# Layer 1's modulation as row sums in the first FFN, two convolution taps as diagonal matmuls

**Profiler page.** One profiled execution on the slowest core, in us unless ns is written; L12 is line 12 of the kernel. 1 busy time (PEld: TensorE's weight loads), 2 busy tenths in 40 slices (PEclk: granted clock), 3 DMA queues, 4 the chain that ended last, 5 costly groups with the idle time before them and its releaser, 6 DMA issues.

```text
span 1664.5 us, 25807 instructions
## 1 busy us (share of the span) xinstructions
PE 1645.6 (99%) x10126; PEld 1437.0 (86%) x10126; DVE 956.1 (57%) x1498; ACT 675.9 (41%) x1015; POOL 174.3 (10%) x190
## 2 busy tenths in 40 slices
PE   8999989999999999999999999999999999999998
PEld 6777758998888888888899999999999888888888
DVE  6999987753433332234358665756566754543445
ACT  4656667632323222223354433324145533332334
POOL 1488841000000000000000000000000000000001
PEclk9999999999999999999999999999999999999999
DMA  9666642121222112212113120212112223232321
GB/s 384 233 236 246 252 190 79 62 86 38 73 70 72 54 63 65 67 59 69 45 52 94 63 76 33 83 51 70 57 59 78 97 88 117 89 100 89 101 88 52
DMA packets 40729, 165.74 MB, mean 100 GB/s; under 512 B 5089, under 2 KB 6369, under 8 KB 34497
## 3 DMA queue, kind: packets, MB, share of 16 engines
q1 hardware_dynamic: 38384, 151.55, 26.5%
q0 software_dynamic: 2256, 12.98, 2.2%
HBM read 162.41 MB, written 2.10 MB: 99 GB/s over the span
## 4 chain that ended last, share of the span: by engine, by line
PE 78%; DVE 5%; ACT 2%; issue 0%; DVEq 0%; ACTq 0%
PE ps L663 78%; DVE rstd L1637 1%; DVE H_lo L1672 1%; DVE w_lo L1631 1%; DVE tmp L1660 1%; DVE sq L1660 0%; DVE rstd L1648 0%; ACT sq L1230 0%; DVE X L1995 0%; ACT tmp L1230 0%; ACT H_hi L1221 0%; DVE H_lo L1670 0%; ACT tmp L1358 0%; DVE conv L2108 0%; PE ps L1076 0%
## 5 line engine op out<-in xcount | busy, mean ns | idle before, releaser
L663 PE MATMUL ps<-H_hi,w_hi 128*128 128x512 f32 (+1 forms) x1712 | 582.9, 340 | 4.0 <-DVE H_lo L1670 2.7
L663 PE MATMUL ps<-H_lo,w_hi 128*128 128x512 f32 (+1 forms) x1712 | 578.4, 338 | 0.0
L663 PE MATMUL ps<-H_hi,w_lo 128*128 128x512 f32 (+1 forms) x1712 | 577.9, 338 | 0.0
L663 PEld LDWEIGHTS ps<-H_hi,w_hi 128*128 128x128 f32 x1712 | 324.6, 190 | 57.2 <-issue 19.1
L663 PEld LDWEIGHTS ps<-H_hi,w_lo 128*128 128x128 f32 x1712 | 324.5, 190 | 35.1
L663 PEld LDWEIGHTS ps<-H_lo,w_hi 128*128 128x128 f32 x1712 | 324.8, 190 | 34.4
L1631 DVE TENSOR_TENSOR w_lo<-w_raw,w_hi 128x1024 fp32r<-128x1024 f32 x208 | 255.2, 1239 | 107.8 <-ACT w_hi L1183 74.8
L663 PE MATMUL ps<-mid_hi,w_hi 128*128 128x512 f32 (+1 forms) x592 | 199.4, 337 | 0.5
L663 PE MATMUL ps<-mid_lo,w_hi 128*128 128x512 f32 (+1 forms) x592 | 198.1, 335 | 0.0
L663 PE MATMUL ps<-mid_hi,w_lo 128*128 128x512 f32 (+1 forms) x592 | 198.1, 335 | 0.0
L2139 DVE SCALAR_TENSOR_TENSOR tmp<-ps,par,tmp 128x511 f32<-128x511 f32 x66 | 41.6, 657 | 231.3 <-ACT tmp L1516 155.0
(11 more groups left out here) (277 smaller groups left out, 2109.6 us busy)
## 6 DMA issues: line engine op xcount, KB each, us to landing
w_raw<-in_w_units SPq DMA_DIRECT2D x190, 512.0 KB, 3.5
ada<-in_ada_groups SPq DMA_DIRECT2D x38, 1024.0 KB, 6.4
w_raw<-in_w_units SPq DMA_DIRECT2D x16, 384.0 KB, 3.3
ada<-in_ada_groups POOLq DMA_DIRECT2D x4, 1024.0 KB, 10.5
ada_more<-in_ada_groups POOLq DMA_DIRECT2D x4, 1024.0 KB, 13.3
X<-in_x_cols SPq DMA_DIRECT2D x4, 768.0 KB, 7.5
w_raw<-in_w_units POOLq DMA_DIRECT2D x2, 512.0 KB, 14.2
ada_half<-in_ada_groups POOLq DMA_DIRECT2D x1, 1024.0 KB, 19.3
```

The costliest lines, as they stand in the source:

```text
L663: return nc.tensor.matmul(o, a, b, start=first, stop=last, skip_group_check=True)
```

**Timings so far.**

| what | us |
|---|---|
| median of runs | 1667.96 |
| profiled execution: its own time | 1666.32 |
| profiled execution: its span | 1664.5 |
| PE busy over the span | 1645.6 (99%) |
| DVE busy over the span | 956.1 (57%) |
| ACT busy over the span | 675.9 (41%) |
| POOL busy over the span | 174.3 (10%) |
| DVE busy, 150 to 200 us (the convolution's loop) | 49.65 of 50.00 |
| PE busy, 150 to 200 us | 50.00 of 50.00 |
| PE: 16 records of one adaptive group, its 4 transposes | 1.92, 0.60 |
| PE: from one half block of gate or value to the next (112.59 to 123.42) | 10.83 |
| DVE: distance of the starts of two neighbouring taps | 0.53 |
| DVE: one weight split, 128x1024 in SBUF (L1631, in the FFN) | 1.22 |

**Reference program.**

```python
silu_c = jax.nn.silu(c)
silu_cc = jax.nn.silu(c_ctx)
for i in range(DEPTH):
    mod_x = (silu_c @ ada_w[i] + ada_b[i])[:, None, :]      # ada_w[i]: 1024 x 6144
    mod_c = (silu_cc @ ada_w[i] + ada_b[i])[None, None, :]
    sx1, cx1, gx1, sx2, cx2, gx2 = jnp.split(mod_x, 6, axis=-1)
    sc1, cc1, gc1, sc2, cc2, gc2 = jnp.split(mod_c, 6, axis=-1)
    ...
def conv_module(h, pw1_w, pw1_b, dw_w, dw_b, ln_g, ln_b, pw2_w, pw2_b):
    z = h @ pw1_w + pw1_b
    a, g = jnp.split(z, 2, axis=-1)
    u = a * jax.nn.sigmoid(g)
    u = dwconv(u, dw_w, dw_b)
    u = jax.nn.silu(layernorm(u, ln_g, ln_b))
    return u @ pw2_w + pw2_b
```

**Modification.** Layer 1's groups leave the convolution and the layer norm. Its weights are laid out anew as 48 tiles of 128 outputs by 1024 inputs. During the first FFN, GpSimd loads these tiles (512 KB each, two buffers), and VectorE makes 64 products with a row of `silu(c)` or `silu(c_ctx)`, each reduced over its row, about three after each hidden tile of the FFN. Each convolution block keeps one group (layer 0's). The first two sum taps of blocks 0 to 6 become diagonal fp32 matmuls on TensorE, with diagonals and the bias made by ScalarE, and VectorE goes on with the other 14 from there. VectorE's FFN loop of layer 0 is unrolled. Some buffers move.

```diff
+PE_SUM = 2
+MOD_TILES = 48
+MOD_BUFS = 2
+MOD_JOBS = [(j, v) for j in range(2 * KT) for v in range(2)] + [(j, 0) for j in range(2 * KT, MOD_TILES)]
+MOD_SLOTS = FT - 1
...
 # GpSimd
+            pool.wait_ge(h_lo_ready, KT * PARTS_BEFORE[3])
+            for v in range(2):
+                pool.dma_start(silu_rows[v], c_rows[v:v + 1, :].to_broadcast([P, D])).then_inc(c_rows_in, 16)
+            for n, (j, _) in enumerate(MOD_JOBS):
+                if n >= MOD_BUFS:
+                    pool.wait_ge(mod_job, n - MOD_BUFS + 1)
+                pool.dma_start(mod_tile[:, n % MOD_BUFS, :], ada_cols[j]).then_inc(mod_tile_in[n % MOD_BUFS], 16)
...
 # TensorE
+            def first_sums(b):
+
+                pe.wait_ge(sum_diag_ready, PE_SUM * (b + 1))
+                pe.wait_ge(both_ready, b + 1)
+                for n in range(PE_SUM):
+                    m = mm(sum_acc, sum_diag[:, n, :], both_phases[:, n:n + HALF], n == 0, n == PE_SUM - 1)
+                m.then_inc(sum_seeded, 1)
+            first_sums(0)
...
-                        if h == 0:
-                            ada_transposes(4 * i + (2 * q + 3))
-                            ada_products(4 * i + (2 * q + 4))
-                    ada_transposes(4 * i + (2 * q + 4))
-                    ada_products(4 * i + (2 * q + 5))
+                    ada_transposes(2 * i + (q + 3))
+                    ada_products(2 * i + (q + 4))
+                    if not (isinstance(i, int) and b == KT - 1):
+                        first_sums(b)
...
-                    if n in (3, 5, 9):
-                        ada_transposes(21 + t)
-                    if n in (3, 5):
-                        ada_products(22 + t)
...
 # ScalarE
+            def sum_diagonals(b):
+
+                for n in range(PE_SUM):
+                    A(sum_diag[:, n, :], ident[:], ACT.Copy, scale=sum_weight(n, b)).then_inc(sum_diag_ready, 1)
...
-                products(b, range(0, 6))
-                ada_copy(2 * b + 5)
-                split_hi(2 * b + 4, (2 * b + 4) % RING)
-                products(b, range(6, 11))
+                products(b, range(0, 4))
+                if b < KT - 1:
+                    act.wait_ge(sum_seeded, b + 1)
+                    A(sum_acc, sum_acc, ACT.Identity, bias=sum_w[:, ODD_TAPS * KT + b:ODD_TAPS * KT + b + 1]) \
+                        .then_inc(sum_biased, 1)
+                if b:
+                    ada_copy(b + 4)
+                products(b, range(4, 11))
...
 # VectorE, convolution block
-                taps(b, range(0, LEAD))
-                ada_sum(4 + 2 * b, 0, 4 + b)
-                taps(b, range(LEAD, 6))
                 split_lo(2 * b + 4, (2 * b + 4) % RING)
-                taps(b, range(6, 12))
-                ada_sum(5 + 2 * b, 1, b)
-                taps(b, range(12, 14))
-                split_lo(2 * b + 5, (2 * b + 5) % RING)
-                taps(b, range(14, EVEN_TAPS))
+                even_tap(b, 0)
+                if b:
+                    ada_sum(b + 3, 0, b + 3)
+                even_tap(b, 1)
+                for j in range(PE_SUM, EVEN_TAPS):
+                    sum_tap(b, j)
+                    if j - PE_SUM + 2 < DVE_EVEN:
+                        even_tap(b, j - PE_SUM + 2)
+                    if j == EVEN_TAPS - 5:
+                        split_lo(2 * b + 5, (2 * b + 5) % RING)
...
 # VectorE, first FFN
+            def mod_jobs(slot):
+
+                for n in range(len(MOD_JOBS) * (slot - 1) // MOD_SLOTS, len(MOD_JOBS) * slot // MOD_SLOTS):
+                    j, c = MOD_JOBS[n]
+                    buf = mod_tile[:, n % MOD_BUFS, :]
+                    dve.wait_ge(silu_rows_ready, 2)
+                    dve.wait_ge(mod_tile_in[n % MOD_BUFS], 16 * (n // MOD_BUFS + 1))
+                    v.tensor_tensor_reduce(buf, buf, silu_rows[c], 1.0, 0.0, ALU.mult, ALU.add,
+                                           accum_out=mod[:, 1, j, c:c + 1]).then_inc(mod_job, 1)
...
+                            if both and f + 2 * i + q:
+                                mod_jobs(f + 2 * i + q)
...
+                        modulation(len(MOD_JOBS), 1, 0, 48, 11)
+                        dve.wait_ge(mod_ready, 14)
                         out_phase_norm(blk, s, x_at, both, 3 + 2 * layer)
```

More of the change, by code:

```diff
@@ L199, in backbone @@
             m32 = sb("m32", [P, 2, TOK], F32, ph)
+            mod_tile = sb("mod_tile", [P, MOD_BUFS, D], F32, ph)
+            ctx_row = sb("ctx_row", [P, D], F32, ph)
         with ExitStack() as ph:
+            zeta = sb("zeta", [P, HEADS, 2, CT], F32, ph)
+            lgam = sb("lgam", [P, 2 * HEADS], F32, ph)
+            ngam = sb("ngam", [P, 2 * HEADS], F32, ph)
+            lgam512 = sb("lgam512", [P, 2 * HEADS], F32, ph)
             y_hi = sb("y_hi", [P, KT, LAT], F32R, ph)
@@ L361, in backbone @@
         last_row = sem("last_row")
+        sum_diag_ready = sem("sum_diag_ready")
+        sum_seeded = sem("sum_seeded")
+        sum_biased = sem("sum_biased")
+        c_rows_in = sem("c_rows_in")
+        silu_rows_ready = sem("silu_rows_ready")
+        mod_tile_in = [sem(f"mod_tile_in{n}") for n in range(MOD_BUFS)]
+        mod_job = sem("mod_job")
         stat_sq_pool = sem("stat_sq_pool")
@@ L537, in load_group @@
             def load_group(m):
-                layer, g = (m % 2, m // 2 - 2 + (4 if m % 2 == 0 else 0)) if m < 20 else (1, m - 12)
                 for half in range(2):
                     sp.wait_ge(ada_done, 2 * m - (1 if m > 5 else 3) + half)
-                    sp.dma_start(ada[:, half], ada_groups[12 * layer + g, half]
-                                 .rearrange("p (k n) -> p k n", n=GROUP * P)).then_inc(ada_in[half], 16)
+                    sp.dma_start(ada[:, half], ada_groups[m, half].rearrange("p (k n) -> p k n", n=GROUP * P)) \
+                        .then_inc(ada_in[half], 16)
             sp.wait_ge(ada_done, 6)
@@ L550, in _ @@
                 load(2 * b + 5, (2 * b + 5) % RING)
-                for m in (2 * b + 5, 2 * b + 6):
-                    if m < 24:
-                        load_group(m)
+                if b + 5 < 12:
+                    load_group(b + 5)
             load_ffn(FFN0)
@@ L916, in pw1_body @@
                         streams = [(slot(0, 1 - h), LATS), (ps[:, 2 if h else 5, 0:CTX], CTXS)]
[L917 to L925, removed]
-                        if h == 0:
-                            ada_transposes(4 * i + (2 * q + 3))
-                            ada_products(4 * i + (2 * q + 4))
-                    ada_transposes(4 * i + (2 * q + 4))
-                    ada_products(4 * i + (2 * q + 5))
+                        unit_product(4 * i + (2 * q + h), 2 * q + h, KT, (H_hi, H_lo), streams,
+                                     first_done=value_lat_done if h else None)
+                    ada_transposes(2 * i + (q + 3))
+                    ada_products(2 * i + (q + 4))
+                    if not (isinstance(i, int) and b == KT - 1):
+                        first_sums(b)
             pw1_body(0)
-            with pe.Fori(1, KT // 2) as i:
+            with pe.Fori(1, KT // 2 - 1) as i:
                 pw1_body(i)
+            pw1_body(KT // 2 - 1)
             def last_taps(b):
@@ L1523, in pairs @@
                             A(mid_hi[:, ds(2 * i + q, 1), 0:w], m32[:, q:q + 1, 0:w], ACT.Copy).then_inc(mid_hi_ready, 1)
+                            if both and c_no == 0 and isinstance(i, int) and q == 0:
+                                act.wait_ge(c_rows_in, 16 * 2)
+                                for v in range(2):
+                                    A(silu_rows[v], silu_rows[v], ACT.Silu).then_inc(silu_rows_ready, 1)
                     if c_no == 0:
@@ L1693, in modulation @@
             def modulation(m, layer, t0, t1, at):
-                dve.wait_ge(mod_sum, m + 1)
+                if layer == 0:
+                    dve.wait_ge(mod_sum, m + 1)
+                else:
+                    dve.wait_ge(mod_job, m)
                 v.tensor_tensor(mod[:, layer, t0:t1, :], mod[:, layer, t0:t1, :],
@@ L1835, in even_tap @@
                         dve.wait_ge(conv_ready, b - 1)
-                    v.scalar_tensor_tensor(tap_even[:, b % 2, :], frm, w, even_acc, ALU.mult, ALU.add)                         .then_inc(even_ready, 1)
+                    v.scalar_tensor_tensor(tap_even[:, b % 2, :], frm, w, even_acc, ALU.mult, ALU.add) \
+                        .then_inc(even_ready, 1)
                     dve.wait_ge(even_ready, b + 1)
[L1839 to L1844, removed]
             def last_block(b):
-                made = (DVE_STEPS - 2) * b
+                made = steps_made[0]
                 at = {}
@@ L2125, in ffn @@
                 steps = 4 if both else 2
+                if both:
+                    v.memset(mod[:, 1, 2 * KT:, 1:2], 0.0)
                 for c_no, n in enumerate(CHUNKS):
@@ L2128, in pairs @@
                         for q in range(2):
-                            if not (isinstance(i, int) and q == 0):
```

(25 more changed lines are left out.)

82 lines of the change are left out of this document (34 added, 48 removed).

**Outcome.** Run time stayed within half a per cent, up by 0.38%.

The kernel with the change takes 1673.72 us (median of seven runs, 1671.65 to 1675.41); the kernel before took 1667.38 us beside it (1665.02 to 1669.21). The ratio is 1.0038, with a 95% interval of 1.0026 to 1.0049: slower by 6.3 us, where 1659.5 us, 8.5 us faster, was forecast. The profiled execution of after is its slowest (1675.41 us), so the two traces stand 9.1 us apart in span.

A forecast was written before the change was run, and what follows sets the result against it. The prediction took VectorE to pace the convolution's loop, with GpSimd next, and TensorE to bound the first FFN. It summed 7.5 + 1.5 - 0.5 = 8.5 us less, to 1659.5 us, range 1654 to 1668.

The forecast's parts named there:

- The gain that was forecast for the convolution's loop: Convolution's loop: about 1.1 us less a block, over seven blocks 7.5 us less.
- the layer norm and the second pointwise product: There TensorE loses about 7 us of groups off the path; leaving copies and reductions of ScalarE and VectorE save 1.5 us.
- the sum: Whole kernel: 7.5 + 1.5 - 0.5 = 8.5 us less, giving 1659.5 us.
- Who sets the pace of the loop: Convolution's loop: VectorE paces at 22.22 us a block; it loses near 1.35, but GpSimd's additions stop the gain at about 1.1.
- The bias: Convolution block: ScalarE's bias after its fourth product should come before VectorE wants it; no size given.
- The FFN's slot: First FFN: three row products and a load wait make VectorE's slot 16.0 us, fitting barely within TensorE's 16.61.
- The strongest way to the other side: First FFN: third load lands in 7.5 us, VectorE's slot is 19.0, time about 1710 us; chance of slower overall 0.13.
- The end of the phase: End of the first FFN's row-product phase: may cost 0.5 us.

**Why the prediction was wrong.**

**What decided.** The gain that was forecast for the convolution's loop, 7.5 us, hardly came: 0.4 us in the traces, and 1.3 to 1.4 with the same loop where the granted clock held. And the change costs in three places that were counted at next to nothing or as a gain. The kernel went from 1667.4 to 1673.7 us. The drain with which GpSimd closes the program is 5.4 us longer, and 2.2 us of that are exposed at the end; 66 small loads put into the kernel before cost 1.8 us by themselves (1667.14 to 1668.95). The four row products behind the last hidden tile hold TensorE up for 1.9 us; with the products one slot earlier the kernel took 1670.80 instead of 1673.72 us, 2.9 less (3.2, with each taken against the kernel before that ran beside it). The granted clock falls in the layer norm, where TensorE lost work that had filled its waits: from the convolution's last value to the norm's first reciprocal it is 3.0 us longer in the trace of the slowest run and 2.8 shorter again in a trace with filler matmuls. In the median time the filler brought 0.5 us by itself and 0.3 to 1.1 on top of the earlier products, neither clear of noise. So the measured times place 1.8 + 3.2 = 5.0 of the 6.3 us with the drain and the last row products; what the clock has in the rest is seen in traces alone.

Between the forecast (8.5 us less) and the two traces (9.1 us more) lie 17.6 us: 7.1 in the loop, 4.0 in the layer norm and the second pointwise product, 2.2 behind the last hidden tile, 2.2 in the drain, and 2.1 in stretches that the sum left as they were.

**Who sets the pace of the loop: half right, and the step that failed.** VectorE was indeed without a gap in the kernel before. The prediction took about 1.35 us of work a block off it and held that GpSimd, idle 1.07 us of 22.2, would stop the gain at 1.1 us. This is what failed: 7.5 us were counted for seven blocks, 0.4 came. GpSimd's idle time was not free room. It is the time in which it waits for ScalarE's first two products, and they wait for VectorE's value; and where that wait is not the last to end, VectorE's own second split waits for ScalarE, which waits for GpSimd to free a product buffer. The block is a round through three engines and not the busy time of one. After the change VectorE waits 0.93 us for GpSimd's addition to the even row, and GpSimd is still idle 1.1 to 1.2. With that one wait taken away (in a kernel that leaves out one tap) the block stayed (21.96 against 21.90 us) and a wait of 1.32 us for ScalarE's high half came up 13 us later. With the half also made before the product that waits for GpSimd the block fell to 21.33 us, with 0 to 0.44 us of idle time for GpSimd where it had 1.1 to 1.2; on top of the filler matmuls and the earlier row products this was worth 3.4 us of time (1669.71 to 1666.35). With VectorE's taps all put back, and one group a block, the kernel took 1673.45 us, the same as with two of them on TensorE (1673.72); the loop's traces differ by 0.5 us where the clock held.

**VectorE's filler was lost.** Before, VectorE began a block with sum taps, which need only its own value, while ScalarE and GpSimd made the even row. The change seeds that chain on TensorE and ScalarE, so VectorE puts the weight split first. The bias did come in time, as the prediction had it. But the split reads two tiles of SBUF and runs beside GpSimd's addition, which takes 1.52 us instead of the 0.88 to 1.04 of before, and that addition is what VectorE then waits for. The Trainium skill, page "SBUF — State Buffer", section "SBUF: two separate sides", says that such a VectorE operation and a GpSimd operation that reads SBUF lock each other out of a shared pair of ports. The trace agrees, with the 0.5 us that the addition grew: it is on record from 125.29 us, the split ends at 125.92, and the addition ends 0.89 us later, as long as an undisturbed one. No run took the split away from the addition alone.

**The layer norm and the second pointwise product.** Counted: 1.5 us less for copies and reductions. Measured: 3.0 us more from the convolution's last value to the norm's first reciprocal (30.01 against 27.03), and 0.5 back after it. The prediction noted that TensorE lost about 7 us of work there and took it to be off the path. It was off the path as work, but with it TensorE had been busy 5.00 us of 5; without it TensorE stood idle for 2.33 us and was busy 3.09, and the granted clock fell from 1.00 to 0.65. With filler matmuls in the same places the clock stayed at 1.00 there and the traced stretch took 27.2 us, before 27.0. How much of this a run loses differs: two other traces without the groups, at 0.69 and 0.66, took 28.6 and 28.4 us; and the kernel before, with 66 small loads added later on, took 28.3 with the clock at 1.00, so that about 1.3 us can be scatter. One, in which all of VectorE's taps were put back and TensorE made these sums without a pause, kept 1.00 and took 27.05 with no filler at all.

**The FFN's slot: right.** Two row products, a wait for the third tile and the third product were put at 16.0 us of VectorE's time against TensorE's 16.61. The period stayed 16.61 us, with 1.7 us of VectorE's idle time left; a product measured 1.22 us and a 512 KB load 3.9 us where 4.5 was allowed. The strongest way to the other side, a third load that lands in 7.5 us and makes 1710 us, did not come.

**The end of the phase: right in kind, mis-sized.** 0.5 us was counted and 2.7 measured. The last slot has four products and two waits for loads, and the sums and gains that follow stand ahead of what ScalarE owes TensorE.

**The end of the program: not in the sum.** GpSimd issues 66 more loads, and its closing drain grew from 8.6 to 14.0 us with them. The sum had no term for that; the trace has 2.2 us of it exposed.

**Open.** The FFN up to its last hidden tile runs 0.8 us longer, and layer 1 1.0 us longer, without a cause found. Part of that may be scatter: in the kernel before with 66 small loads in its first FFN, layer 1 took 790.5 us, between the 790.0 of before and the 791.0 of after. The first convolution block is 0.5 us longer than before (22.94 against 22.43) in every trace of this loop, also without a cause found; the second, 0.6 longer, was 0.4 shorter than before (22.0 us) in two traces in which the clock held there. Nor was it shown why the clock differs from run to run of one kernel, or whether ScalarE's earlier split would have shortened the block by itself.

**What to carry to other kernels.**

Idle time of an engine in a loop is room only when what ends that idle time does not itself hang on the engine that you relieve: follow the releasers once round the loop, and if they close, the round's length is the period, and taking one wait away moves it to the next link. Work off the critical path that is taken from TensorE may have held the clock, as here; look at TensorE's idle time and the granted clock of just that stretch, in more than one trace. And where background work is dealt out to the slots of a loop, leave the last slot empty if, as here, what follows waits for it.

**What was not expected of the hardware.**

- GpSimd's closing drain grew with the number of loads that it had issued, not with their size: 8.6 us before, 14.0 us with 66 more loads, of 4 KB or of 512 KB. With the added loads the last 2.4 us of the span are SyncE's wait for the end of it, before 0.2.
- The granted clock fell to 0.65 behind a stretch in which TensorE had been busy 3.1 us of 5, and to 0.59 and 0.50 where a loop of 21.33 us a block had led into the norm; with filler matmuls it stayed at 1.00 there in three traces, though two of them fell to 0.76 and 0.66 later on. The busy share did not settle it: behind 3.09 us of 5 (75 to 80 us) the clock fell to 0.66, and behind 3.11 in the same place of a kernel with the same loop it stayed at 1.00. The same kernel's runs differed in it: mean clocks from 0.992 to 0.995 went with spans from 1673.6 down to 1669.9 us. Across kernels the mean clock doesn't give the time: with VectorE's taps put back it was 0.990 to 0.992, and the time was the same (1673.45).
- GpSimd's addition of 128x393 took 1.36 to 1.52 us beside VectorE's weight split in blocks 1 to 6, 0.88 to 1.04 beside sum taps. The split kept its 1.23 us there; with both of VectorE's waits in the loop taken away, where it began beside another of GpSimd's additions, it took up to 1.93.
- A row product with its sum (128x1024, fp32, both inputs in SBUF) took 1.22 us, as much as the weight split, and 0.08 us to read the sum.
